# Where the adaLN modulation is multiplied: sums on VectorE or column groups on TensorE, and where ScalarE loads its root table

## The chip, the cores and the metric

One core of one Trainium2 chip. The metric is the device time of one execution in microseconds (us), as the median of several runs. Everything is f32.

## What is computed

A two-layer hybrid backbone works on 384 tokens: 128 context tokens and 256 latent ones, model width 1024. Each layer modulates a normalised input, runs three token mixers on it (A: grouped attention, B: latent attention, C: a gated recurrence), merges them with sigmoid gates, projects, and then runs a mixture of 16 experts. Both halves of a layer are scaled, shifted and gated by six vectors that come from a conditioning vector, one vector for the context and one for the latent tokens:

```python
def trunk_layer(x, cvec, ctx, lb, lp):
    mod = jax.nn.silu(cvec) @ w_mod + b_mod            # 1024 -> 6 * 1024
    sh1, sc1, g1, sh2, sc2, g2 = jnp.split(mod[..., None, :], 6, axis=-1)
    h = rms_norm(x, n1) * (1 + sc1) + sh1
    mix, ctx_out = token_mixer(h, ctx, lb, w_in, ...)
    x = x + g1 * mix
    h = rms_norm(x, n2) * (1 + sc2) + sh2
    x = x + g2 * hier_moe(h, wg, bg, we, be, e_gate, e_up, e_down)
    return x, ctx_out
```

The product `silu(c) @ w_mod` reads 6144 columns of 1024 weights in each layer, for two conditioning vectors (context and latent). This product is what the change is about.

## The kernel before

**Slabs.** All weights lie in HBM as slabs of 128 partitions x 4096 values (2 MB). One queue, SyncE's, loads them in one fixed order (`slab_order`) into a ring of four slots `sb_slabs` and three more slots in the arena for expert slabs (`slab_slots`). Ahead of each load SyncE waits until the slab that lay in the slot has been used; while it waits, everything behind it in the order waits too. A slab of `w_in`, of a branch or of the output projection is released by the matmul that closes it (a semaphore named `bank_full` and a number, since the matmul fills a PSUM bank).

**Modulation slabs.** `w_mod` makes twelve slabs of 512 columns in each layer, m0 to m11, 24 in all. In a slab the 1024 rows lie as eight pieces (k) of 128 partitions. The first four of layer 0 (m0 to m3) stand at the very start: `first_rows` multiplies a slab on TensorE, eight matmuls with N = 512, where piece k goes into the column group 32·(k % 4) of the array, so that a PSUM bank holds four partial row pairs; ScalarE copies the bank to SBUF (`first_copy`), and `first_turn` adds the four groups up and turns them into columns with four matmuls against a selection matrix (SEL).

**Sites.** The other 20 slabs are worked off at twelve named places (`GAPS`). On VectorE `gap` stands for `sum_modulation` (L1587, L1590): 16 operations over 128x512 values, one for each piece and conditioning vector, each multiplying by a per-partition scalar of `cv` and adding. On TensorE `gap` stands for `modulation` (L949): eight matmuls with N = 1 against a column of ones, which sum over the partitions and turn the result into columns. On VectorE `gap_done` then adds the bias into `mod` (L1598). In layer 0 the sites are kr, kc, qb (in the input projection, beside the keys and queries of mixers A and B), fb00, fb01, fb10, fb11 (in front of the two halves hh = 0 and 1 of mixer C), gc, g2, g5 (in the merges), o0, o1 (in the output projection); these take m4 to m11 of layer 0 and m0 to m3 of layer 1. Layer 1 has the eight sites fb00 to o0 for its m4 to m11. A modulation slab is released by its last VectorE operation (semaphore `mod_partial`).

**What sets the order.** It is written out by hand: each engine has its own program, in which the work and the waits stand in a fixed order. On TensorE the line L893 is the helper for all large products (`gemm`), L975 the head norms, L903 and L914 the norm of the input, L1187 the score products of mixer C. In the input projection the order is qr, kc, their head norms, then bwq (queries of B, 24 matmuls of 96 rows), bwkv (keys and values of B), then attention. In mixer C each half hh runs gates (fb), queries (qc), then three batches of 128 tokens (tt), shared by VectorE and GpSimd, with TensorE filling in merges of the other mixers. After it come eight merges of mixer C (j = 0 to 7, each a gate product of eight matmuls and a branch product of four; the gate's weights are slab g20 for j < 4 and g21 after), the output projection (j = 0 to 7, slabs o0 and o1), the norm, the router, and the experts, whose slabs eg, eu, ed follow in the same queue; the first three of them are loaded ahead (behind br2, g20 and g21).

**Norm and root.** For a norm, ScalarE squares the input (`squares_x`, L1329), TensorE sums the squares (L903), ScalarE takes the root (`root`, L1342), for which it loads another activation table first, and VectorE takes the reciprocal.

Of the kernel before, what the change touches and what calls it, by code (L numbers as in the profile page):

```python
# [22 lines left out]
ALU = mybir.AluOpType  # L23
# [3 lines left out]
P = 128  # L27
# [59 lines left out]
GAPS = [list(zip(("kr", "kc", "qb", "fb00", "fb01", "fb10", "fb11", "gc", "g2", "g5", "o0", "o1"),  # L87
                 [(0, i) for i in range(NEXT, NMOD)] + [(1, i) for i in range(NEXT)])),
        list(zip(("fb00", "fb01", "fb10", "fb11", "gc", "g2", "g5", "o0"), [(1, i) for i in range(NEXT, NMOD)]))]
# [10 lines left out]
def slab_order():  # L100

    out = [(0, f"m{i}", SLAB) for i in range(NEXT)]
    for l in range(DEPTH):
        for n, s in MIXER:
            out.append((l, n, s))
            if n in AHEAD:
                out.append((l, AHEAD[n], SLAB))
            out += [(ml, f"m{i}", SLAB) for gap, (ml, i) in GAPS[l] if LOADED_AFTER[gap] == n]
        out += [(l, n, SLAB) for n in EXPERT_SLABS[EXTRA:]]
# [38 lines left out]
def program(nc, A, known):  # L148
# [5 lines left out]
    with ExitStack() as ctx:  # L154
# [215 lines left out]
        def sums_in(flat):  # L370
            return flat.rearrange("p (g n) -> p g n", g=2)

        n_sums = 2 * 4 * P
        mixer_c = arena[:, o0 + 2 * BT * T:o0 + 2 * BT * T + n_sums]
        sums_of = {}
        for plan in GAPS:
            for gap, key in plan:
                if gap in ("kr", "kc", "qb"):
                    sums_of[key] = (early, sums_in(mixer_c))[key[1] % 2]
                elif gap[:2] == "fb":  # L380
                    i = int(gap[3])
                    sums_of[key] = sums_in(region[:, end - (2 - i) * n_sums:end - (1 - i) * n_sums])
                else:
                    i = ("gc", "g2", "g5", "o0", "o1").index(gap)
                    sums_of[key] = sums_in(region[:, 4 * T + (i % 4) * n_sums:4 * T + (i % 4 + 1) * n_sums])
# [489 lines left out]
        def _(pe):  # L875
# [42 lines left out]
            def first_rows(i):  # L918

                key = ("mr", i)  # L920
                ps, _ = take(key)
                pe.wait_ge(*loaded(0, f"m{i}"))
                w = W(0, f"m{i}").rearrange("p (k n) -> p k n", k=KT)
                for k in range(KT):
                    q = 32 * (k % 4)
                    mm = nc.tensor.matmul(ps[q:q + 32, :], lhsT=cv[:, 2 * k:2 * k + 32], rhs=w[:, k, :], start=(k < 4), stop=(k >= 4))
                mm.then_inc(*fills(key))

            def first_turn(i):

                key = ("mod", 0, i)
# [3 lines left out]
                pe.wait_ge(*freed_by(("mr", i)))  # L935
                for c in range(4):
                    mm = nc.tensor.matmul(ps[:, 2 * c:2 * c + 2], lhsT=early[:, i % 2, c * P:(c + 1) * P], rhs=con[:, SEL:SEL + 2], start=True, stop=True)
                mm.then_inc(*fills(key))

            def modulation(l, i):  # L940
# [12 lines left out]
            def gap(l, name):  # L953
                for n, key in GAPS[l]:
                    if n == name:
                        modulation(*key)
# [53 lines left out]
            first_rows(0)  # L1010
            first_rows(1)
            first_turn(0)
            norm(0, 1)
            first_rows(2)
            first_turn(1)
# [1117 lines left out]
```

## Time and profile before

| | |
|---|---|
| median of 3 runs | 1916.47 us (1911.09 to 1921.84) |
| profiled execution, own time | 1922.2 us |
| profiled execution, span | 1920.3 us |
| mean granted TensorE clock, share of 2.4 GHz | 0.945 |
| busy: TensorE / VectorE / ScalarE / GpSimd | 1716.0 / 984.2 / 339.9 / 352.8 us |
| chain that ended last: TensorE / DMA / VectorE | 77% / 9% / 7% |

All durations below are from the profiled execution. Times of a start count from the start of its span. A "record" is what the profiler writes for an instruction; for an f32 matmul it writes two, so that eight matmuls show as x16; some records can be missing. "Idle before" is the time for which the engine had stood still, and the name behind the arrow is what ended it. The granted clock is a mean over a stretch: the clock has two levels, 1.2 and 2.4 GHz, and 1.00 is the upper one.

### The profile page before, as it was taken

Reading aid. Unit: us, or ns where it says so; the run is one execution under the profiler, and the core shown is the slowest. Engines: PE = TensorE matmul, PEld = TensorE weight load, DVE = VectorE, ACT = ScalarE, POOL = GpSimd, SP = SyncE. Lnnn points to the kernel's source line nnn. Section 1 sums busy time; section 2 is a strip of 40 time slices with the busy share of each in tenths; the row PEclk is TensorE's granted clock in tenths of the full one; section 3 lists DMA queues with packets and bytes.
Section 4 is the critical chain, followed back from the end, with each engine's and each line's share of the span. In section 5 each row is a group of like instructions: output and inputs, shape, how many; then the busy total and the mean of one; then the engine's idle time right before and its main releaser. Section 6 shows DMA issues by size and latency. Waiting matters only on the chain.

```text
span 1920.3 us, 21005 instructions
## 1 busy us (share of the span) xinstructions
PE 1716.0 (89%) x8006; PEld 1014.9 (53%) x8006; DVE 984.2 (51%) x2072; ACT 339.9 (18%) x768; POOL 352.8 (18%) x454
## 2 busy tenths in 40 slices
PE   5997999899889979999869999998988998899983
PEld 2654656666556646454346465665665554544432
DVE  2586748868855640110045585788786652210103
ACT  2124510010010031110012461100100102211102
POOL 0000108707700000000000001582573000000000
PEclk8997999999999989999969999998998999899997
DMA  9242032042045436999931300411413443399992
GB/s 401 91 159 88 7 129 95 19 163 88 35 181 219 166 142 265 419 430 428 399 150 69 134 1 28 176 44 66 175 45 128 190 197 149 155 405 430 429 422 119
DMA packets 30204, 356.90 MB, mean 186 GB/s; under 512 B 4368, under 2 KB 5616, under 8 KB 8208
## 3 DMA queue, kind: packets, MB, share of 16 engines
q1 hardware_dynamic: 26416, 341.65, 43.6%
q0 software_dynamic: 2816, 7.51, 1.0%
q10 hardware_dynamic: 864, 6.29, 0.8%
q8 instruction: 69, 1.13, 0.2%
q14 instruction: 39, 0.32, 0.1%
HBM read 346.49 MB, written 11.04 MB: 186 GB/s over the span
## 4 chain that ended last, share of the span: by engine, by line
PE 77%; DMA 9%; DVE 7%; issue 5%; ACT 2%; SPq 0%; DVEq 0%; ACTq 0%; POOLq 0%
PE bank L893 43%; PE bank L549 10%; DMA sb_slabs<-in_W 5%; PE bank L1187 5%; PE bank L520 4%; PE bank L578 4%; PE bank L1036 2%; DMA sb_arena<-in_W 2%; PE bank L1145 2%; PE bank L949 2%; PE bank L1128 1%; DVE sb_arena L1590 1%; DMA sb_arena<-ybuf 1%; PE bank L1272 1%; DVE sb_arena L1566 1%
## 5 line engine op out<-in xcount | busy, mean ns | idle before, releaser
L893 PE MATMUL bank<-sb_arena,sb_slabs 128*128 128x384 f32 (+3 forms) x2016 | 695.4, 502 | 6.1 <-ACT sb_arena L1508 5.1
L893 PEld LDWEIGHTS bank<-sb_arena,sb_slabs 128*128 128x128 f32 (+2 forms) x2016 | 383.3, 194 | 275.6 <-issue 59.5
L1590 DVE SCALAR_TENSOR_TENSOR sb_arena<-sb_slabs,sb_cv,sb_arena 128x512 f32<-128x512 f32 x280 | 187.2, 745 | 0.0
L1942 POOL DMA_INDIRECT ybuf<-sb_arena,sb_idx x16 | 15.9, 991 | 837.0 <-ACT sb_arena L642 837.0
L549 PE MATMUL bank<-sb_slabs,sb_arena 128*64 128x512 f32 x544 | 154.3, 594 | 0.0
L549 PE MATMUL bank<-sb_arena 128*64 128x512 f32 x480 | 142.7, 602 | 12.6 <-DMA sb_arena<-in_W 7.9
L1187 PE MATMUL bank<-sb_arena 128*128 128x128 f32 x768 | 107.5, 287 | 34.3 <-issue 28.3
L1187 PEld LDWEIGHTS bank<-sb_arena 128*128 128x128 f32 x768 | 100.4, 199 | 54.4 <-issue 41.5
L520 PEld LDWEIGHTS bank<-sb_arena 128*128 128x128 f32 x768 | 91.5, 200 | 18.1 <-issue 11.4
L520 PE MATMUL bank<-sb_arena 128*128 128x128 f32 x768 | 94.5, 285 | 6.5 <-DVE sb_arena L675 6.5
L1566 DVE RECIPROCAL sb_arena<-sb_arena 128x384 f32<-128x384 f32 x22 | 56.1, 2549 | 82.3 <-ACT sb_arena L1342 82.3
L578 PE MATMUL bank<-sb_slabs,sb_arena 128*64 128x512 f32 x320 | 88.4, 607 | 2.4 <-issue 2.4
L549 PEld LDWEIGHTS bank<-sb_arena 128*64 128x64 f32 x480 | 46.6, 138 | 81.0 <-issue 81.0
L893 PE MATMUL bank<-sb_tmp,sb_slabs 128*128 128x384 f32 x256 | 84.0, 488 | 2.6 <-issue 2.6
L549 PEld LDWEIGHTS bank<-sb_slabs,sb_arena 128*64 128x64 f32 x544 | 48.4, 137 | 69.9 <-issue 69.9
L416 POOL TENSOR_TENSOR sb_arena<-sb_arena 64x256 f32<-64x256 f32 x84 | 74.6, 888 | 0.0
L702 DVE TENSOR_TENSOR sb_arena<-sb_arena,bank 128x512 f32<-128x512 f32 x16 | 11.0, 688 | 123.7 <-PE bank L549 123.7
L415 POOL TENSOR_TENSOR sb_arena<-sb_arena 64x256 f32<-64x256 f32 x84 | 68.7, 818 | 6.6
L1461 ACT ACTIVATE sb_arena<-bank 128x384 f32<-128x384 f32 x32 | 15.7, 491 | 304.6 <-PE bank L893 304.6
L416 DVE TENSOR_TENSOR sb_arena<-sb_arena 64x256 f32<-64x256 f32 x84 | 69.0, 822 | 0.0
L893 PEld LDWEIGHTS bank<-sb_tmp,sb_slabs 128*128 128x128 f32 x256 | 48.2, 190 | 36.1 <-issue 3.8
L712 DVE COPY sb_arena<-bank 128x512 f32<-128x512 f32 x16 | 11.1, 692 | 107.9 <-PE bank L578 107.9
(225 smaller groups left out, 2062.5 us busy)
## 6 DMA issues: line engine op xcount, KB each, us to landing
sb_slabs<-in_W SPq DMA_DIRECT2D x114, 2048.0 KB, 13.2
sb_arena<-in_W SPq DMA_DIRECT2D x42, 2048.0 KB, 17.5
sb_slabs<-in_W SPq DMA_DIRECT2D x6, 1024.0 KB, 7.5
sb_arena<-ybuf ACTq DMA_DIRECT2D x6, 1024.0 KB, 7.0
sb_slabs<-in_W SPq DMA_DIRECT2D x2, 1152.0 KB, 9.4
sb_xT<-in_xT SPq DMA_DIRECT2D x1, 1536.0 KB, 12.4
out_y<-sb_arena SPq DMA_DIRECT2D x2, 768.0 KB, 3.3
sb_con<-in_con SPq DMA_DIRECT2D x1, 833.0 KB, 4.6
```

The costliest lines, as they stand in the source:

```text
L415: E.tensor_tensor(halves(Ql[n][r], qs), halves(qd[r, :, cols], qs), halves(Pp[r], qs), ALU.mult)
L416: E.tensor_tensor(halves(Kl[n][r], ks), halves(Kg[r, :, cols], ks), halves(Rr[r], ks), ALU.mult).then_inc(*signal(f"lev_{tag}", (l, hh, tt ...
L520: mm = nc.tensor.matmul(ps[:, i * P:(i + 1) * P], lhsT=htok[:, t, c * P:(c + 1) * P], rhs=pick[:, p % 2, t, :], start=(t == 0), stop=(t == ...
L549: mm = nc.tensor.matmul(ps[half, :], lhsT=hg[:, k, half], rhs=w[i][:, k, :], start=(k == 0), stop=(k == KT - 1))
L578: mm = nc.tensor.matmul(ps[n][half, :], lhsT=actT[:, f, half], rhs=w[i][:, f, n * 512:(n + 1) * 512], start=(f == 0), stop=(f == FT - 1))
L893: mm = nc.tensor.matmul(out, lhsT=w, rhs=a, start=(i == 0), stop=(i == n - 1))
L949: mm = nc.tensor.matmul(ps[:, 2 * c + g:2 * c + g + 1], lhsT=sums_of[l, i][:, g, c * P:(c + 1) * P], rhs=con[:, ONES:ONES + 1], start=True ...
L1036: mm = nc.tensor.matmul(banks[c][:, 0:T], lhsT=tile(l, "qa", c)[:, k, :], rhs=hT[:, k, :], start=(k == 0), stop=(k == KT - 1))
L1145: mm = nc.tensor.matmul(ps[HD * i:HD * i + HD, 0:P], lhsT=v, rhs=probsT[:, u % 2, i, t * P:(t + 1) * P], start=(t == 0), stop=(t == len(ke ...
L1187: mm = nc.tensor.matmul(ps[:, d * P:(d + 1) * P], lhsT=kk, rhs=qq, start=True, stop=True)
L1566: step(V.reciprocal(std[:, s, :], std[:, s, :]))
L1590: ins = V.scalar_tensor_tensor(sums[:, g, 0:n], w[:, k, 0:n], cv[:, 2 * k + g:2 * k + g + 1], sums[:, g, 0:n], ALU.mult, ALU.add)
```

## The change

All 24 slabs take the way that the first four had. `mod_rows`, `mod_copy` and `mod_turn` replace `first_rows`, `first_copy` and `first_turn`, and `sum_modulation` is gone from VectorE. At each site TensorE now has two steps, `site_rows` (eight matmuls, N = 512, in four column groups) and, at a later place, `site_turn` (four matmuls, N = 2); ScalarE copies between them (`site_copy`), VectorE adds the bias (`site_add`). The copied rows lie in `early` (sites kr, kc, qb), in `QP` (fb sites; GpSimd and VectorE overwrite it in a half's batches, so GpSimd waits for the turn of fb01 or fb11 first), or in a part of `region`. A modulation slab is released by its rows on TensorE. Besides, `squares_x` issues a root of one column ahead of the squares, at all norms but the first, so that the root's table is loaded there.

```diff
@@ TensorE
-            def modulation(l, i):
+            def mod_turn(l, i):
...
-                pe.wait_ge(*made("mod_summed", (l, i)))
+                pe.wait_ge(*freed_by(("mr", l, i)))
                 for c in range(4):
-                    for g in range(2):
-                        mm = nc.tensor.matmul(ps[:, 2 * c + g:2 * c + g + 1], lhsT=sums_of[l, i][:, g, c * P:(c + 1) * P],
-                                              rhs=con[:, ONES:ONES + 1], start=True, stop=True)
+                    mm = nc.tensor.matmul(ps[:, 2 * c:2 * c + 2], lhsT=rows_of[l, i][:, c * P:(c + 1) * P], rhs=con[:, SEL:SEL + 2], start=True, stop=True)
...
-                gap(l, "kr")
+                site_rows(l, "kr")
...
                 for j in range(KT):
                     merge(l, 2, j)
                     if j == 2:
-                        gap(l, "gc")
+                        site_rows(l, "gc")
                     if j == 5:
-                        gap(l, "g2")
+                        site_turn(l, "gc")
+                        site_rows(l, "g2")
...
@@ ScalarE
+                if l or which == 2:
+                    col = 8 + 2 * l + which
+                    nc.scalar.activation(small[:, col:col + 1], eps[:, 0:1], ACT.Sqrt)
                 for k in range(KT):
...
+            def mod_copy(l, i):
+
+                key = ("mr", l, i)
                 sc.wait_ge(*full(key))
-                nc.scalar.activation(early[:, i % 2, :], held(key)[:, :], ACT.Copy).then_inc(*frees(key))
+                nc.scalar.activation(rows_of[l, i], held(key)[:, :], ACT.Copy).then_inc(*frees(key))
...
@@ VectorE
-            def sum_modulation(l, i):
...
-                gap(l, "kr")
                 r = rstd(("hn", l, "qr"))
...
-                gap_done(l, "kr")
-                gap(l, "kc")
                 ve.wait_ge(*freed_by(("qb", l, HEADS - 1)))
+                site_add(l, "kr")
...
-                gap(l, "qb")
-                gap_done(l, "kc")
+                site_add(l, "kc")
...
+                site_add(l, "o1")
                 V.tensor_reduce(rt[:, 160:160 + NE], held(key)[:, TT * NE:2 * TT * NE].rearrange("p (t n) -> p n t", t=TT), AX, ALU.add).then_inc(*frees(key))
...
@@ GpSimd
+                    if tt == 0:
+                        po.wait_ge(*full(("mod", *GAPS[l][f"fb{hh}1"])))
                     po.wait_ge(*made("fk_ready", (l, hh, 3)))
...
@@ SyncE
                     elif pn[0] == "m":
-                        if (pl, int(pn[1:])) < (0, NEXT):
-                            sp.wait_ge(*full(("mr", int(pn[1:]))))
-                        else:
-                            sp.wait_ge(*made("mod_summed", (pl, int(pn[1:]))))
+                        sp.wait_ge(*full(("mr", pl, int(pn[1:]))))
```

**TensorE in the front of layer 0**, from the last projection in front of bwq to the first scores of the attention. Before (`sb_con` x1 is the old turn, 96x384 bwq, 128x512 bwkv):

```order
L893 MATMUL bank<-sb_arena,sb_slabs 128x384 x8
L949 MATMUL bank<-sb_con,sb_arena 128x1 x8
L975 MATMUL bank<-sb_tmp,sb_con 128x384 x2
L893 MATMUL bank<-sb_arena,sb_slabs 96x384 x24
L949 MATMUL bank<-sb_con,sb_arena 128x1 x8
L893 MATMUL bank<-sb_arena,sb_slabs 128x512 x8
L893 MATMUL bank<-sb_slabs,sb_arena 128x512 x8
L949 MATMUL bank<-sb_con,sb_arena 128x1 x8
L893 MATMUL bank<-sb_arena 128x128 x2
```

and after (`sb_cv` 32x512 are a slab's rows, 128x2 its turn):

```order
L887 MATMUL bank<-sb_arena,sb_slabs 128x384 x8
L922 MATMUL bank<-sb_slabs,sb_cv 32x512 x8
L962 MATMUL bank<-sb_tmp,sb_con 128x384 x2
L887 MATMUL bank<-sb_arena,sb_slabs 96x384 x24
L934 MATMUL bank<-sb_con,sb_arena 128x2 x4
L922 MATMUL bank<-sb_slabs,sb_cv 32x512 x8
L887 MATMUL bank<-sb_arena,sb_slabs 128x512 x8
L887 MATMUL bank<-sb_slabs,sb_arena 128x512 x8
L934 MATMUL bank<-sb_con,sb_arena 128x2 x4
L922 MATMUL bank<-sb_slabs,sb_cv 32x512 x8
L887 MATMUL bank<-sb_arena 128x128 x2
```

The old turns of kr, kc and qb stood where their sums had to be done; now the rows stand at these places, and each turn one step later, that of qb behind this piece.

**TensorE in mixer C's merges and the output projection of layer 0.** Each merge is twelve matmuls `sb_arena,sb_slabs` 128x384, each step of the output projection eight `sb_tmp,sb_slabs`. Before:

```order
L893 MATMUL bank<-sb_arena,sb_slabs 128x384 x36
L949 MATMUL bank<-sb_con,sb_arena 128x1 x8
L893 MATMUL bank<-sb_arena,sb_slabs 128x384 x36
L949 MATMUL bank<-sb_con,sb_arena 128x1 x8
L893 MATMUL bank<-sb_arena,sb_slabs 128x384 x24
L893 MATMUL bank<-sb_tmp,sb_slabs 128x384 x16
L949 MATMUL bank<-sb_con,sb_arena 128x1 x8
L893 MATMUL bank<-sb_tmp,sb_slabs 128x384 x16
L949 MATMUL bank<-sb_con,sb_arena 128x1 x8
```

and after:

```order
L887 MATMUL bank<-sb_arena,sb_slabs 128x384 x36
L922 MATMUL bank<-sb_slabs,sb_cv 32x512 x8
L887 MATMUL bank<-sb_arena,sb_slabs 128x384 x36
L934 MATMUL bank<-sb_con,sb_arena 128x2 x4
L922 MATMUL bank<-sb_slabs,sb_cv 32x512 x8
L887 MATMUL bank<-sb_arena,sb_slabs 128x384 x24
L887 MATMUL bank<-sb_tmp,sb_slabs 128x384 x16
L934 MATMUL bank<-sb_con,sb_arena 128x2 x4
L922 MATMUL bank<-sb_slabs,sb_cv 32x512 x8
L887 MATMUL bank<-sb_tmp,sb_slabs 128x384 x16
```

The turn behind the third merge has become the rows of gc, and each later old turn a new turn and the next slab's rows.

**SyncE's queue of loads in layer 0**, from the state's output (`out_new_s`) to the loads around g21, with the semaphores that each waits for. Before; the fifth row is the modulation slab m0 of layer 1, then g21, then the expert slab eu0:

```order
L1966 DMA out_new_s<-sb_arena 128x512 [waits bank_free6]
L1971 DMA sb_arena<-in_W 128x4096
L1971 DMA sb_slabs<-in_W 128x4096 [waits bank_full6]
L1971 DMA sb_arena<-in_W 128x4096
L1971 DMA sb_slabs<-in_W 128x4096 [waits mod_partial]
L1971 DMA sb_slabs<-in_W 128x4096 [waits bank_full5]
L1971 DMA sb_arena<-in_W 128x4096 [waits dma_out]
L1971 DMA sb_slabs<-in_W 128x4096 [waits bank_full6]
```

and after, where m0 and g21 are the row with x2:

```order
L1949 DMA out_new_s<-sb_arena 128x512 [waits bank_free5]
L1954 DMA sb_arena<-in_W 128x4096
L1954 DMA sb_slabs<-in_W 128x4096 [waits bank_full5]
L1954 DMA sb_arena<-in_W 128x4096
L1954 DMA sb_slabs<-in_W 128x4096 [waits bank_full4] x2
L1954 DMA sb_arena<-in_W 128x4096 [waits dma_out]
```

The order of the loads is the same; m0, in the slot of the slab of site gc, waited for VectorE's sum (`mod_partial`) and waits now for TensorE (`bank_full4`), with g21 and eu0 behind it.

## Rows read from the trace of the kernel before

**Rows 1.** The page, chain that ended last, shares of the span by engine

```profile
PE 77%; DMA 9%; DVE 7%; issue 5%; ACT 2%; SPq 0%; DVEq 0%; ACTq 0%; POOLq 0%
```

**Rows 2.** In order of time, start: start, us, engine, line, out<-in, records [idle before]

```profile
21.39 3.64 PE L926 MATMUL bank<-sb_slabs,sb_cv 128*32 128x512 f32 x16 [4.76 <-DMA sb_slabs<-in_W]
...
33.55 1.92 PE L926 MATMUL bank<-sb_slabs,sb_cv 128*32 128x512 f32 x16
35.41 1.13 PE L914 MATMUL bank<-sb_arena,sb_con 128*128 128x96 f32 x8
36.37 1.87 PE L937 MATMUL bank<-sb_con,sb_arena 128*128 128x2 f32 x16
```

**Rows 3.** In order of time, front and attention of layer 0

```profile
112.66 1.54 PE L975 MATMUL bank<-sb_tmp,sb_con 128*128 128x384 f32 x4
115.16 18.53 PE L893 MATMUL bank<-sb_arena,sb_slabs 128*96 128x384 f32 x48 [0.97 <-DVE sb_arena L1637]
...
144.50 9.36 DVE L1590 SCALAR_TENSOR_TENSOR sb_arena<-sb_slabs,sb_cv,sb_arena 128x512 f32<-128x512 f32 x14
...
153.99 3.78 PE L893 MATMUL bank<-sb_slabs,sb_arena 128*128 128x512 f32 x4 [6.49 <-DVE sb_mod L1598]
...
159.76 1.14 PE L893 MATMUL bank<-sb_arena 64*128 64x128 f32 x8
...
232.92 20.87 PE L893 MATMUL bank<-sb_slabs,sb_arena 128*128 128x512 f32 x48
```

**Rows 4.** Stretches: us; PE, PEld, DVE, ACT, POOL busy; PEclk, DMA share, GB/s

```profile
116.00:134.00 18.00, 18.00 (x53) 9.00 (x52) 12.69 (x20) 4.51 (x10) 0.00 (x0) 0.86 0.46 175
...
150.00:160.00 10.00, 6.01 (x24) 3.94 (x26) 3.93 (x7) 0.60 (x1) 0.00 (x0) 0.66 0.52 190
```

**Rows 5.** In order of time, the same place of layer 1

```profile
1061.16 22.51 PE L893 MATMUL bank<-sb_arena,sb_slabs 128*96 128x384 f32 x64
1083.50 7.03 PE L893 MATMUL bank<-sb_slabs,sb_arena 128*128 128x512 f32 x16
1090.46 1.14 PE L893 MATMUL bank<-sb_arena 64*128 64x128 f32 x8
...
1159.43 11.00 PE L893 MATMUL bank<-sb_slabs,sb_arena 128*128 128x512 f32 x25
```

**Rows 6.** In order of time, half hh = 0 of mixer C, layer 0

```profile
289.70 1.13 PE L1187 MATMUL bank<-sb_arena 128*128 128x128 f32 x8 [1.48 <-DVE sb_arena L1772]
...
314.81 1.26 POOL L427 TENSOR_TENSOR sb_arena<-sb_arena 64x512 f32<-64x512 f32 x1
...
319.67 0.68 DVE L427 TENSOR_TENSOR sb_arena<-sb_arena 64x512 f32<-64x512 f32 x1
```

**Rows 7.** In order of time, merges of mixer C in layer 0

```profile
575.39 24.89 PE L893 MATMUL bank<-sb_arena,sb_slabs 128*128 128x384 f32 x72 [2.57 <-ACT sb_arena L1508]
...
588.64 0.81 SPq L1971 DMA_DIRECT2D sb_slabs<-in_W  x2
...
600.11 1.84 PE L949 MATMUL bank<-sb_con,sb_arena 128*128 128x1 f32 x16
...
601.81 10.57 PE L893 MATMUL bank<-sb_arena,sb_slabs 128*128 128x384 f32 x32
```

**Rows 8.** Stretch from these issues on, columns as in rows 4

```profile
588.64:600.14 11.50, 11.50 (x39) 6.73 (x37) 2.12 (x4) 0.98 (x2) 0.00 (x0) 1.00 0.91 366
```

**Rows 9.** The page, DMA issues: engine, operation, count, KB each, median us to landing

```profile
sb_slabs<-in_W SPq DMA_DIRECT2D x114, 2048.0 KB, 13.2
```

**Rows 10.** In order of time, first norm of layer 1 and second norm of layer 1

```profile
980.59 2.79 PE L903 MATMUL bank<-sb_tmp,sb_con 128*32 128x96 f32 x64 [4.36 <-DVE sb_xT L740]
...
982.06 1.28 ACT L1342 ACT_TABLE_LOAD   x1
...
1616.95 3.17 PE L903 MATMUL bank<-sb_tmp,sb_con 128*32 128x96 f32 x64 [0.70 <-ACT sb_tmp L1329]
...
1619.71 1.28 ACT L1342 ACT_TABLE_LOAD   x1
```

More of the change, by code:

```diff
@@ L107, in slab_order @@
                 out.append((l, AHEAD[n], SLAB))
-            out += [(ml, f"m{i}", SLAB) for gap, (ml, i) in GAPS[l] if LOADED_AFTER[gap] == n]
+            out += [(ml, f"m{i}", SLAB) for site, (ml, i) in GAPS[l].items() if LOADED_AFTER[site] == n]
         out += [(l, n, SLAB) for n in EXPERT_SLABS[EXTRA:]]
@@ L367, in program @@
         fill = {(hh, tt): [(hh, j) for j in range(3 * tt, min(3 * tt + 3, KT))] for hh, tt in batches}
[L370 to L375, printed above, removed]
-        for plan in GAPS:
[L377 to L382, printed above, removed]
-                else:
-                    i = ("gc", "g2", "g5", "o0", "o1").index(gap)
-                    sums_of[key] = sums_in(region[:, 4 * T + (i % 4) * n_sums:4 * T + (i % 4 + 1) * n_sums])
+        rows_of = {(0, i): early[:, i % 2, :] for i in range(NEXT)}
+        for plan in GAPS:
+            for site, key in plan.items():
+                if site in ("kr", "kc", "qb"):
+                    rows_of[key] = early[:, key[1] % 2, :]
+                elif site[:2] == "fb":
+                    rows_of[key] = QP[:, int(site[3]), :, :].rearrange("p a n -> p (a n)")
+                else:
+                    rows_of[key] = region[:, 4 * T:4 * T + 4 * P]
         FILL_STEPS = {3: (0, 1, 2, 3, 5), 2: (0, 2, 4)}
@@ L916, in norm_spread, with mod_rows @@
                 mm.then_inc(*fills(("nb", l, which)))
[L918 to L931, printed above, removed]
+            def mod_rows(l, i):
+                key = ("mr", l, i)
                 ps, reader = take(key)
@@ L934, in first_turn @@
                     pe.wait_ge(*reader)
-                pe.wait_ge(*freed_by(("mr", i)))
-                for c in range(4):
-                    mm = nc.tensor.matmul(ps[:, 2 * c:2 * c + 2], lhsT=early[:, i % 2, c * P:(c + 1) * P], rhs=con[:, SEL:SEL + 2], start=True, stop=True)
+                pe.wait_ge(*loaded(l, f"m{i}"))
+                w = W(l, f"m{i}").rearrange("p (k n) -> p k n", k=KT)
+                for k in range(KT):
+                    q = 32 * (k % 4)
+                    mm = nc.tensor.matmul(ps[q:q + 32, :], lhsT=cv[:, 2 * k:2 * k + 32], rhs=w[:, k, :],
+                                          start=(k < 4), stop=(k >= 4))
                 mm.then_inc(*fills(key))
-            def modulation(l, i):
+            def mod_turn(l, i):
                 key = ("mod", l, i)
@@ L1366, in _ @@
             nc.scalar.activation(lbw[:, 2:4, :], lbw[:, 0:2, :], ACT.Exp).then_inc(*signal("lbexp", 0))
-            first_copy(0)
-            first_copy(1)
+            mod_copy(0, 0)
+            mod_copy(0, 1)
             squares_x(0, 1)
-            first_copy(2)
-            first_copy(3)
+            for i in (2, 3):
+                sc.wait_ge(*full(("mod", 0, i - 2)))
+                mod_copy(0, i)
             for l in range(DEPTH):
@@ L1534, in _ @@
                 sc.wait_ge(dma_out, 16 * (5 * l + 5))
+                if "o1" in GAPS[l]:
+                    sc.wait_ge(*full(("mod", *GAPS[l]["o1"])))
                 for t in range(TT):
@@ L1599, in modulation, with site_add @@
                                 par[:, l, BM + 4 * i:BM + 4 * i + 4].unsqueeze(2).broadcast_to([P, 4, 2]), ALU.add).then_inc(*frees(("mod", l, i)))
-            def gap(l, name):
-                for n, key in GAPS[l]:
-                    if n == name:
-                        sum_modulation(*key)
-            def gap_done(l, name):
-                for n, key in GAPS[l]:
-                    if n == name:
-                        modulation(*key)
+            def site_add(l, site):
+                if site in GAPS[l]:
+                    modulation(*GAPS[l][site])
             def norm(l, which):
@@ L1800, in _ @@
                             place(n)
+                            if tt == 0 and n == 0:
+                                site_add(l, f"fb{hh}1")
                             if n in FILL_READ[len(fill[hh, tt])]:
```

118 lines of the change are left out of this document (59 added, 59 removed).

## The prediction

> **What bounds the kernel now.** I read the chain that ended last first: TensorE holds 77% of it, VectorE 7% [rows 1]. So VectorE's sums cost time only where TensorE waits for them, and what the change gives TensorE to do costs in full wherever TensorE does not wait. I then went through the program in order of time, at each place of an old sum or turn. At the start four slabs already go the new way, which prices it [rows 2]. The front of layer 0 has three sums, and three of its rows name VectorE or a sagging clock [rows 3, 4]; layer 1 has the same code there without a sum, so it stands as the model [rows 5]. The four batches of mixer C are shared by three engines [rows 6]. In the merges TensorE runs without a gap [rows 7], and a DMA view and the page's median show when the slabs land that it needs next [rows 8, 9]. The two norms show the table loads [rows 10].
>
> **Prices.** A slab's rows took 35.41 − 33.55 = 1.86 us at full clock, 3.64 at the low clock after a wait [rows 2]; the turn into a column 1.87 us for two, 0.93 for one [rows 2]. Together 2.8 us of TensorE. The old turn alone took 601.81 − 600.11 = 1.70 [rows 7]. So each of the 20 slabs adds 1.1 us to TensorE where nothing covers it, against some 10 us of VectorE (14 of a sum's 16 operations took 9.36 [rows 3]), which are worth what TensorE waited for them.
>
> **A. Front and attention of layer 0: −14.4.** Before, bwq starts at 115.16 after 0.97 us of waiting for a normalised piece (L1637) that was queued behind the kr sum; without that it starts where the matmul before it ends, 112.66 + 1.54 = 114.20 [rows 3] (the rows of kr, 1.86, stand where the old turn, 1.84, stood). Then 6.49 us of waiting at 153.99: the bank that the product needs is freed by L1598, the add behind the qb sum of 144.50 to 153.86 [rows 3]. bwq itself takes 18.53 us, in layer 1 22.51 for it and 16 more matmuls, which take 7.03, so 15.5. Layer 0 runs it at a granted clock of 0.86, and in the stretch with the 6.49 us of waiting it is 0.66, means over the levels of 1.2 and 2.4 GHz [rows 3 to 5]. Layer 1 goes from bwq to the first scores in 1090.46 − 1061.16 = 29.3 us [rows 5]. The new layer 0 adds two turns and two rows, 2 × 2.79 = 5.6: scores at 114.2 + 29.3 + 5.6 = 149.1 instead of 159.76, **−10.7**. The attention takes 232.92 − 159.76 = 73.2 us in layer 0 and 1159.43 − 1090.46 = 69.0 in layer 1 [rows 3, 5]; with the turn of qb about 69.5, **−3.7**. Of this the waits (0.97 + 6.49) are the sure part, the clock the unsure one.
>
> **B. The batches of mixer C: +1.** Per half layer, up to the first batch: before two old turns, 2 × 1.70, and 1.48 us of waiting for VectorE's L1772 (289.70 [rows 6]), which stood behind two sums and two adds, 4.88 in all; after, two rows and two turns, 5.6. That is +0.7, four times +2.7 if nothing hides it. VectorE's chain ends the batch (319.67 + 0.68 = 320.35 against GpSimd's 316.07 [rows 6]), loses its adds ahead of it, and TensorE then waits for it anyway, so part is hidden. I take **+1**; the ends are +4 (with the low clock in some) and −4 (1 us each, below the 1.48 that its L1772 costs now). GpSimd's new wait is for the turn of the second slab (its rows lie in the buffer that GpSimd overwrites); behind it stands GpSimd's whole half of the batch. The turn follows the first matmuls of the batch, with which GpSimd used to start: at most 1.13 + 0.93 = 2.1 us later [rows 2, 6]. Its 320.35 − 316.07 = 4.3 us of slack cover that; without them it would cost up to 2.1 each time.
>
> **C. Merges and output projection: +6.8.** TensorE does not stop here [rows 7], so its additions count: the rows of gc instead of the old turn +0.15, then for g2, g5 and o0 2.78 − 1.70 = +1.08 each, 3.4 a layer. The turn of o0 and the rows of o1 stand before the norm, where TensorE waits for ScalarE's squares (0.70 at 1616.95 [rows 10]); I take nothing for these. VectorE's sums here ended nobody's wait.
>
> **D. A new stall in the merges: +11.8.** What is moved here is a release. The slot of the modulation slab of the site gc (m11, in layer 1 m8) was given back by VectorE's last sum; now by the rows, and these stand on TensorE behind the third merge. SyncE has one queue in order, and behind that wait stand three slabs: the next modulation slab, g21, and the expert slab eu0. Before they were issued at 588.64 [rows 7]. After, only when the rows end, T (about 602 on before's scale, 600.11 + 1.86). The fourth merge covers 24 matmuls, 24 × 10.57 / 32 = 7.9 us [rows 7], and then TensorE needs g21, the second in the queue. In the 11.5 us from 588.64 to 600.14, 366 GB/s make 4.2 MB, two slabs, at 0.91 of the DMA engines [rows 8]; the median slab lands 13.2 us from its issue [rows 9]. So the wait is 11.5 − 7.9 = 3.6 to 13.2 − 7.9 = 5.3; I take 4.4. After waits TensorE runs on at a low clock: 3.78 us for four matmuls at 153.99 where 48 took 20.87, so 1.74 for four [rows 3]; after 2.57 of waiting 72 matmuls took 24.89 against 72 × 0.33 = 23.8 [rows 7]. 1.5 us for this. 5.9 a layer, **+11.8**; ends 2 × 3.6 = 7 and 2 × 7.3 = 15.
>
> **E. Table load ahead of the squares: 0.** In layer 1's first norm the load ends at 982.06 + 1.28 = 983.34, the matmuls that the root reads at 980.59 + 2.79 = 983.38: it is hidden already. In the second norm it ends at 1620.99 and the matmuls at 1616.95 + 3.17 = 1620.12, so 0.9 at most is gained there [rows 10], and in layer 0 the turn and rows ahead of that norm give it back. The final norm is taken like the first. The Trainium skill (ScalarE: Activation LUTs, What ACT_TABLE_LOAD costs) gives 2.66 us for a switch, load and drain; by it four loads taken off the path would be an estimate of 10.6 us, and the sum −5.2 instead of +5.4. The trace does not bear it out here: the load takes 1.28 and stands beside the norm's matmuls.
>
> **F. Routing: +0.2.** The add of o1 stands in VectorE's chain in front of the expert choice of layer 0. Such an add with its hand-over took 153.99 − 153.86 = 0.13 [rows 3]; I take 0.2. The copies of the rows on ScalarE cost nothing: its share of the chain is 2% [rows 1], and each turn stands a merge or a projection behind its copy. The experts follow and only shift.
>
> **Sum**: −14.4 + 1 + 6.8 + 11.8 + 0 + 0.2 = **+5.4** on the profiled execution's own 1922.2 us: 1927.6. That execution is 5.7 us above the median of the three runs, 1916.5, so the forecast by the median is **1922**.
>
> **Rivals.** R1, **no stall**: g21 is there in time, because the modulation slab and g21 are not served one behind the other or the merge order leaves more than 7.9 us. Against it: the queue is in order and the need is counted in matmuls. Then +5.4 − 11.8 = −6.4: **1910**. R2, **slower**: TensorE keeps its low clock in the front of layer 0. The model of layer 1 holds bwq at 15.5 and the attention at 69; if layer 0's clock is low there for a reason other than the waits, bwq stays 18.5 and the attention 73.2, A shrinks by 3.0 + 3.7, and the sum is +12.1: **1929**. It decides once more than 4.2 of these 6.7 us stay away. For it: 18.53 comes before the 6.49 wait, not after it. Against: a wait of 0.97 stands in front of it. R3, **faster**: VectorE's relief shows in full, each batch starting without its 1.48 us (−5.9 instead of +1), and there is no stall: +5.4 − 6.9 − 11.8 = −13.3: **1903**. For it: VectorE is the engine that ends the batches; against: it needs two things at once. That the change does not do what it says, that is, that the four column groups run one after another, would make a slab's rows 16 × 20.87 / 48 = 7.0 us; 1.86 excludes it [rows 2, 3].
>
> **How the numbers follow.** Forecast 0.55, R1 0.12, R2 0.20, R3 0.13. A measurement of this kernel tells about 0.5% (9.6 us) from no change: 1907 and 1926 are the limits. The forecast lies within, with 0.05 of its 0.55 above; R1 within; R2 above; R3 below. So faster 0.13, same 0.62, slower 0.25. The range: D's and B's ends together move the forecast by −9.8 and +6.2, so 1912 to 1928; with R1 (1910) and R2 (1929) and some 2 to 3 us of the runs' own scatter it becomes 1908 to 1932, and leaves out R3 and little else.
>
> **What would show it.** Right for A: no wait on L1598 before the scores, bwq in about 15.5, attention about 69. Right for D: TensorE idle 3.6 to 5.3 us for a slab four merges into mixer C, in both layers, SyncE issuing three slabs together when the rows of gc end. Right for C: 2.8 us between the merges in place of 1.70. Wrong if the merges have no gap (R1), if bwq keeps 18.5 (R2), if the batches end earlier by over 1 us each (R3), or if some other slab of the 20, whose release also moved from VectorE to TensorE, comes late.

## The result, and the profile after

| | before | after |
|---|---|---|
| median (12 runs each) | 1916.87 us | 1926.53 us |
| lowest to highest | 1911.09 to 1921.84 | 1921.73 to 1930.55 |
| ratio, 95% interval | | 1.0050 (1.0038 to 1.0061) |
| profiled execution, own time / span | 1922.2 / 1920.3 | 1924.9 / 1923.1 |
| chain that ended last: TensorE / VectorE / DMA | 77 / 7 / 9% | 80 / 3 / 10% |

The changed kernel is slower by 0.5%, +9.6 us with the interval 7.3 to 11.7. The forecast was 1922, +5.4; the time lies within the range of 1908 to 1932. The two profiled executions show only +2.7, since that of before lies 5.3 above the median of its 12 runs and that of after 1.6 below. So each kernel was profiled once more (before_again, after_again, below), and the stages are read from both pairs. The spans of the pairs differ by 5.9 us in the mean, not by 9.6, so the table shows the places; the sizes come from the experiments. A stage runs from the first TensorE instruction of one place to that of the next:

| us | before | again | after | again |
|---|---|---|---|---|
| layer 0, start to first scores | 159.8 | 154.6 | 146.4 | 146.5 |
| attention | 73.2 | 73.1 | 70.9 | 69.4 |
| mixers up to the output projection | 410.9 | 410.7 | 418.5 | 419.9 |
| output projection | 46.7 | 46.7 | 49.7 | 49.7 |
| second norm up to the router | 8.3 | 8.3 | 5.8 | 5.8 |
| router, experts | 281.8 | 280.7 | 278.8 | 279.5 |
| layer 1, norm to first scores | 109.9 | 108.4 | 111.3 | 111.4 |
| attention | 69.0 | 69.2 | 69.4 | 70.8 |
| mixers up to the output projection | 411.7 | 411.7 | 420.0 | 418.8 |
| output projection | 45.8 | 45.8 | 48.0 | 48.0 |
| second norm up to the router | 8.8 | 9.2 | 8.0 | 8.4 |
| router, experts | 281.0 | 281.8 | 282.2 | 281.3 |

The shape is the forecast one: the front of layer 0 gains, the mixers and the output projection of both layers lose. The second norm of layer 0 gains too, which I had not expected.

The front of layer 0 after, in order of time (start, us, engine, line, out<-in, records, idle before and its releaser), from the last projection to the first scores and on to the end of the attention:

```profile
108.41 1.93 PE L922 MATMUL bank<-sb_slabs,sb_cv 128*32 128x512 f32 x16
110.26 1.56 PE L962 MATMUL bank<-sb_tmp,sb_con 128*128 128x384 f32 x4
111.66 15.64 PE L887 MATMUL bank<-sb_arena,sb_slabs 128*96 128x384 f32 x48
...
146.44 1.14 PE L887 MATMUL bank<-sb_arena 64*128 64x128 f32 x8
149.61 0.69 PE L1117 MATMUL bank<-sb_con,sb_tmp 128*128 128x128 f32 x2 [2.03 <-DVE sb_tmp L1712]
...
217.35 2.84 PE L887 MATMUL bank<-sb_slabs,sb_arena 128*128 128x512 f32 x6
```

Beside [rows 3], bwq starts without a wait and takes 15.64 us instead of 18.53, and the wait of 6.49 for L1598 is gone. What is left is a wait of 2.03 us for VectorE's first softmax values; it stood there before too (1.83 us), layer 1 has it as well (2.00 us in all traces), and it matters below.

The merges of mixer C in layer 0 after, in order of time, TensorE and SyncE's issues:

```profile
558.37 25.15 PE L887 MATMUL bank<-sb_arena,sb_slabs 128*128 128x384 f32 x72 [2.57 <-ACT sb_arena L1521]
...
583.46 1.92 PE L922 MATMUL bank<-sb_slabs,sb_cv 128*32 128x512 f32 x16
...
585.31 8.01 PE L887 MATMUL bank<-sb_arena,sb_slabs 128*128 128x384 f32 x24
585.44 0.81 SPq L1954 DMA_DIRECT2D sb_slabs<-in_W  x2
...
598.01 18.24 PE L887 MATMUL bank<-sb_arena,sb_slabs 128*128 128x384 f32 x48 [4.69 <-DMA sb_slabs<-in_W]
...
616.08 0.95 PE L934 MATMUL bank<-sb_con,sb_arena 128*128 128x2 f32 x8
...
616.96 1.92 PE L922 MATMUL bank<-sb_slabs,sb_cv 128*32 128x512 f32 x16
...
618.82 15.75 PE L887 MATMUL bank<-sb_arena,sb_slabs 128*128 128x384 f32 x48
```

Read from the third line on. The rows of gc end at 585.31; at 585.44 SyncE issues the two slabs that had waited for them. TensorE has work for one more merge, 8 us, then stands 4.69 us for g21, which is in at 598.0, 12.2 us after its own issue. The three loads that were issued together land one behind the other; this is the line of the view of SyncE's issues from 585.3 to 586.8 us (the slab of the modulation, g21, eu0):

```profile
DMA to landing us min/median/max: 7.7/12.2/16.5
```

Then 48 matmuls take 18.24 us where the same 48 take 15.75 a little later. The granted clock of the same stretches (us; busy PE, PEld, DVE, ACT, POOL; PEclk, DMA share, GB/s) tells the second part:

```profile
585.31:593.30 7.99, 7.99 (x28) 4.47 (x24) 0.00 (x0) 1.09 (x2) 0.00 (x0) 1.00 0.88 332
593.30:598.00 4.70, 0.02 (x1) 0.00 (x0) 1.12 (x2) 0.00 (x0) 0.00 (x0) 0.81 1.03 439
598.00:616.00 18.00, 17.99 (x48) 10.46 (x49) 1.11 (x2) 0.98 (x2) 0.00 (x0) 0.86 0.48 204
618.80:634.50 15.70, 15.70 (x52) 9.04 (x48) 1.28 (x3) 1.58 (x3) 0.00 (x0) 1.00 0.37 134
```

While TensorE stands, the DMA engines are busy throughout (share 1.03, 439 GB/s): the transfer is under way, and what came late is its issue. After the wait the clock is 0.86, a mean of the levels of 1.2 and 2.4 GHz. Layer 1 has the same picture (same view, layer 1):

```profile
1532.56 18.59 PE L887 MATMUL bank<-sb_arena,sb_slabs 128*128 128x384 f32 x48 [4.66 <-DMA sb_slabs<-in_W]
```

The first batch of mixer C in layer 0 after, with the last instructions of GpSimd and VectorE:

```profile
273.80 1.16 PE L1180 MATMUL bank<-sb_arena 128*128 128x128 f32 x8
...
274.79 0.95 PE L934 MATMUL bank<-sb_con,sb_arena 128*128 128x2 f32 x8
...
300.82 1.46 POOL L421 TENSOR_TENSOR sb_arena<-sb_arena 64x512 f32<-64x512 f32 x1
...
303.88 0.68 DVE L421 TENSOR_TENSOR sb_arena<-sb_arena 64x512 f32<-64x512 f32 x1
304.65 0.63 PE L1194 MATMUL bank<-sb_con,sb_arena 128*128 128x128 f32 x4 [1.91 <-issue]
```

From the first to the last line it is 30.85 us; before, 289.70 to the like product at 320.45, 30.75. GpSimd starts later and ends at 302.28, still 2.3 us before VectorE. The wait of 1.48 in front of the batch is gone [rows 6], and this batch is no shorter for it.

And the second norm of layer 0, before (L903 sums the squares, L1272 is the router):

```profile
690.54 2.27 PE L903 MATMUL bank<-sb_tmp,sb_con 128*32 128x96 f32 x64
...
694.96 2.00 PE L914 MATMUL bank<-sb_arena,sb_con 128*128 128x96 f32 x8 [2.16 <-DVE sb_arena L1574]
698.82 8.17 PE L1272 MATMUL bank<-sb_arena,sb_par 128*32 128x384 f32 x16 [1.85 <-ACT sb_arena L1525]
```

and after:

```profile
683.76 1.92 PE L922 MATMUL bank<-sb_slabs,sb_cv 128*32 128x512 f32 x16
...
685.50 1.51 PE L897 MATMUL bank<-sb_tmp,sb_con 128*32 128x96 f32 x64
...
688.36 1.10 PE L908 MATMUL bank<-sb_arena,sb_con 128*128 128x96 f32 x8 [1.34 <-DVE sb_arena L1596]
...
691.31 7.02 PE L1274 MATMUL bank<-sb_arena,sb_par 128*32 128x384 f32 x16 [1.85 <-ACT sb_arena L1544]
```

With the rows of o1 right in front of the norm, the sums of squares take 1.51 us instead of 2.27 and the product L908 1.10 instead of 2.00. TensorE also waits less in the norm (1.34 instead of 2.16); that is the early root, since alone_root has the 1.34 without these rows, and c_early 2.08 with them. The router's product (8.17 and 7.02) shows nothing of the change: in layer 0 it took 7.02 to 7.09 in alone_a and alone_b too, whose norm is the old one, and 7.89 in gc_early, whose norm is the new one.

### The profile page after: what moved, and what is told of

Same layout as the page of the kernel before. It is cut to its first block, busy times and chain, and to the rows that moved or that the text cites. A ratio compares the mean times of both kernels' runs of the same rounds, so it can differ in the third digit from the quotient of the medians.

```text
span 1923.1 us, 21048 instructions
## 1 busy us (share of the span) xinstructions
PE 1725.3 (90%) x8166; PEld 1002.8 (52%) x8166; DVE 773.7 (40%) x1752; ACT 352.3 (18%) x792; POOL 351.1 (18%) x454
## 4 chain that ended last, share of the span: by engine, by line
PE 80%; DMA 10%; issue 4%; DVE 3%; ACT 1%; SPq 0%; DVEq 0%; ACTq 0%; POOLq 0%
PE bank L887 44%; PE bank L543 10%; DMA sb_slabs<-in_W 7%; PE bank L1180 5%; PE bank L514 4%; PE bank L572 4%; PE bank L1023 2%; DMA sb_arena<-in_W 2%; PE bank L922 2%; PE bank L1134 2%; PE bank L1117 1%; PE bank L934 1%; PE bank L962 1%; DMA sb_arena<-ybuf 1%; PE bank L1274 1%
## 5 line engine op out<-in xcount | busy, mean ns | idle before, releaser
L887 PE MATMUL bank<-sb_arena,sb_slabs 128*128 128x384 f32 (+3 forms) x2016 | 696.8, 503 | 14.5 <-DMA sb_slabs<-in_W 9.3
L543 PEld LDWEIGHTS bank<-sb_slabs,sb_arena 128*64 128x64 f32 x544 | 48.5, 137 | 69.9 <-issue 69.9
L1743 DVE TENSOR_TENSOR sb_arena<-bank,sb_arena 128x384 f32<-128x384 f32 x32 | 17.8, 557 | 153.3 <-PE bank L887 129.9
L409 POOL TENSOR_TENSOR sb_arena<-sb_arena 64x256 f32<-64x256 f32 x84 | 69.5, 827 | 6.6
L1473 ACT ACTIVATE sb_arena<-bank 128x384 f32<-128x384 f32 x32 | 15.7, 491 | 297.3 <-PE bank L887 297.3
L1783 DVE COPY_PREDICATED sb_arena<-sb_lmask,bank 128x512 f32<-128x512 uint8 x84 | 61.2, 729 | 12.3 <-PE bank L1180 9.9
L922 PE MATMUL bank<-sb_slabs,sb_cv 128*32 128x512 f32 x384 | 49.2, 633 | 18.3 <-DMA sb_slabs<-in_W 18.3
```

Source lines behind the costliest of these rows:

```text
L409: E.tensor_tensor(halves(Ql[n][r], qs), halves(qd[r, :, cols], qs), halves(Pp[r], qs), ALU.mult)
L543: mm = nc.tensor.matmul(ps[half, :], lhsT=hg[:, k, half], rhs=w[i][:, k, :], start=(k == 0), stop=(k == KT - 1))
L887: mm = nc.tensor.matmul(out, lhsT=w, rhs=a, start=(i == 0), stop=(i == n - 1))
L1783: V.copy_predicated(Am[:, :, :], lmask[:, n - 1, :].unsqueeze(1).broadcast_to([P, 4, P]), v).then_inc(*frees(key))
```

## The experiments

### The change in parts

Four kernels do one part of the change each on the kernel before. For the first three, each site is looked up in a list; sites in it go the new way, all others the old one (the old functions and their places are kept beside the new ones).

```diff
+ON_PE = ("kr", "kc", "qb")
...
             def site_rows(l, site):
-                if site in GAPS[l]:
+                if site in GAPS[l] and site in ON_PE:
                     mod_rows(*GAPS[l][site])
...
+            def gap(l, site):
+                if site in GAPS[l] and site not in ON_PE:
+                    modulation(*GAPS[l][site])
```

**alone_a**: the list above, no early root.

> The kernel before with only the three slabs of the sites kr, kc and qb (layer 0's front) as rows and turns on TensorE; all others stay sums on VectorE, no early root. My theory (the waits of 0.97 and 6.49 us go and the low clock of the front goes with them): -14.4 us, bwq in 15.5 us, attention in about 69.5. Rival (the low clock in the front belongs to the one profiled execution, which was 5.7 us above the median, and only the waits and VectorE's place in the chain are won): -8 to -10 against the median.

Measured: ratio 0.9943 (0.9924 to 0.9962), −10.9 us (−14.6 to −7.3). The gain is there; 14.4 lies just in the interval, and the rival's 8 to 10 too. Its trace has bwq at 15.64 us and no wait in front of it; its attention takes 72.2 us, not 69.5. Its granted clock in front of the attention and at its start:

```profile
112.00:134.00 22.00, 22.00 (x82) 10.86 (x81) 8.80 (x8) 8.23 (x16) 0.00 (x0) 1.00 0.48 174
134.00:150.00 16.00, 14.18 (x57) 6.36 (x55) 5.73 (x10) 8.63 (x16) 0.00 (x0) 1.00 0.69 262
150.00:160.00 10.00, 9.79 (x52) 6.61 (x52) 7.65 (x31) 5.39 (x18) 0.00 (x0) 0.66 0.88 377
```

In front of the scores the clock is now at its upper level throughout, but after the wait of 2.03 us for the softmax it is 0.66 all the same. Layer 1, the model for the 69.5, has this wait and a low clock behind it too, already in the kernel before (TensorE in order of time, then the stretch behind the wait):

```profile
1093.61 0.84 PE L1128 MATMUL bank<-sb_con,sb_tmp 128*128 128x128 f32 x2 [2.00 <-DVE sb_tmp L1716]
```

```profile
1094.00:1104.00 10.00, 9.35 (x59) 5.39 (x59) 8.58 (x33) 6.80 (x24) 0.00 (x0) 0.85 0.32 138
```

How long the low clock lasts differs between executions: over the fourteen traces of this document layer 1's attention, whose code no kernel changes, took 69.0 to 70.8 us, 69.9 in the mean. The prediction's 69.0, from one trace, is the short end of this.

**alone_b**: the list is ("fb00", "fb01", "fb10", "fb11"); GpSimd waits for the turn.

> The kernel before with only the eight slabs of the fb sites (four per layer, in front of mixer C's halves) as rows and turns on TensorE. My theory (TensorE gets 5.6 us where it had 4.88 with the wait, part of it hidden): +1, between 0 and +2.7. Rival (VectorE bounds these batches, so its relief shows in full): -5.9.

Measured: 1.0020 (1.0004 to 1.0035), +3.8 us. The mixers were shorter in the trace (409.8 and 410.0 against 410.9 and 411.7), the experts of layer 1 longer (285.6 against 281.0 and 281.8). These do not fit together, so a second run follows.

> The kernel with only the fb sites on TensorE once more: the first time it came out at +3.8 us (0.8 to 6.7) although its trace showed mixer C shorter by 1.1 and 1.7 us; the trace had 1.6 us more in layer 1's attention and 4.5 more in the experts of layer 1. My theory (these two are scatter between executions): mixer C again shorter by 1 to 2 us in each layer, the attention and the experts as in the kernel before, the time 0 to +3. Rival (the experts of layer 1 come later because of the change): 285 us there again, +4 or more.

Measured: 1.0008 (0.9996 to 1.0021), +1.5 us. The experts of layer 1 now took 281.3 us, so the 285.6 was scatter of one execution; the mixers took 409.7 and 408.8. The rival of −5.9 is excluded by both intervals. Where the 3 to 4 us that the mixers gain in the traces go is not settled. The intervals of the two runs (0.8 to 6.7 and −0.8 to 4.0 us) say that the part gains at most 0.8 us and costs at most a few.

**alone_c**: the list is ("gc", "g2", "g5", "o0", "o1").

> The kernel before with only the nine slabs of the sites gc, g2, g5, o0, o1 (merges and output projection) as rows and turns on TensorE. My theory (2.8 us of TensorE a slab where it never waits, and g21 late behind the rows of gc in both layers): 6.8 + 11.8 + 0.2 = +19, with a wait for a slab of 3.6 to 5.3 us in each layer. Rival (no stall): +7. Rival (the stall alone costs only its idle time, no clock after it): about +16.

Measured: 1.0107 (1.0085 to 1.0129), +20.5 us (16.3 to 24.7). The wait for g21 in layer 0 was 4.75 us, and 48 matmuls behind it took 17.92; in layer 1 they were 4.72 and 18.52. Both rivals lie below the interval, that without a stall far outside, that without the clock just outside.

**alone_root**: an empty list, and the root of one column ahead of the squares.

> The kernel before with only the root of one column ahead of the squares at all norms but the first. My theory (the load stood beside the norm's matmuls already): 0, at most 1 us of gain in the second norm of each layer. Rival (each of the four loads was on the path with its drain): -10.6.

Measured: 0.9981 (0.9968 to 0.9994), −3.6 us (−6.1 to −1.2). The second norm of layer 0 in its trace (ScalarE and TensorE):

```profile
687.02 0.20 ACT L1374 ACTIVATE sb_small<-sb_eps 128x1 f32<-128x1 f32 x1 [47.17 <-PE bank L905]
...
687.13 3.40 ACT L1379 ACTIVATE sb_tmp<-sb_xT 128x384 f32<-128x384 f32 x8
688.59 2.36 PE L915 MATMUL bank<-sb_tmp,sb_con 128*32 128x96 f32 x64
...
691.02 0.34 ACT L1392 ACTIVATE sb_arena<-bank,sb_eps 128x96 f32<-128x96 f32 x1 [0.49 <-PE bank L915]
```

The root starts 0.07 us after the matmuls end (688.59 + 2.36 = 690.95); before it started 0.88 after them, at 693.69 against 690.54 + 2.27. So each second norm gains some 0.8 (norm to router 8.28 to 7.45 in layer 0, 8.75 and 9.18 to 8.28 in layer 1), 1.6 in all. The remaining 2 of the 3.6 are not located; the interval reaches down to 1.2. The Trainium skill (ScalarE: Activation LUTs, What ACT_TABLE_LOAD costs) gives 2.66 us for a switch, which for four would be an estimate of 10.6. The measurement excludes that here: in the second norms 0.9 of the load's 1.28 us stood behind the matmuls, in layer 1's first norm none of it [rows 10].

**Do the parts add up?** −10.9 + 2.7 (the mean of 3.8 and 1.5) + 20.5 − 3.6 = +8.7, measured +9.6 for all. They do, within the intervals of the parts.

### The late release

**gc_early**: the changed kernel with the rows of gc and their copy two merges earlier.

```diff
                 for j in range(KT):
                     merge(l, 2, j)
-                    if j == 2:
+                    if j == 0:
                         site_rows(l, "gc")
...
-                    if j == 2:
+                    if j == 0:
                         site_copy(l, "gc")
```

> The changed kernel with the rows of gc and their copy behind the first merge of mixer C instead of the third, nothing else; SyncE's three slabs are then issued two merges earlier. My theory (the wait for g21 and the low clock behind it are the price of the late release): no wait for a slab in the merges, 2 x 5.9 = 11.8 us less than the changed kernel by my sizes, 2 x (4.7 + 2.6) = 14.6 by the changed kernel's trace. Rival (the merges wait for the DMA's throughput, whenever the slabs are issued): the wait moves to another slab and the time is the same.

Measured: 0.9963 (0.9950 to 0.9975) against the kernel before, so 0.9963 / 1.0050 = 0.9913 against the changed kernel, −16.7 us; the two intervals leave some 3 us on either side, so the 14.6 from the changed kernel's trace is within and the 11.8 is not. Its merges run in one piece, and no slab is waited for in either layer (order of time, layer 0):

```profile
564.45 9.67 PE L887 MATMUL bank<-sb_arena,sb_slabs 128*128 128x384 f32 x24 [2.56 <-ACT sb_arena L1521]
574.05 1.92 PE L922 MATMUL bank<-sb_slabs,sb_cv 128*32 128x512 f32 x16
575.90 38.97 PE L887 MATMUL bank<-sb_arena,sb_slabs 128*128 128x384 f32 x120
614.71 0.95 PE L934 MATMUL bank<-sb_con,sb_arena 128*128 128x2 f32 x8
```

The stall was the release's place. The rival (throughput of the DMA) falls: the same bytes, asked for two merges earlier, are in time.

**c_early**: the same two lines in alone_c, so that the stall and the added TensorE work come apart.

> The kernel before with the nine slabs of gc, g2, g5, o0, o1 as rows and turns on TensorE, and the rows of gc behind the first merge instead of the third. It has the added TensorE work of these sites without the late release. My theory (work 6.8 + 0.2, stall all of the rest): +7 against the kernel before, no wait for a slab in the merges. Rival (some of the work is given back at the second norm, where TensorE comes warm from the rows of o1 and runs the router's products faster, as the changed kernel's trace has it, some 2 us in layer 0): +4 to +5.

Measured: 1.0029 (1.0015 to 1.0042), +5.6 us (2.9 to 8.1), no wait for a slab in the merges. So the work of these nine slabs costs 5.6 and the late release 20.5 − 5.6 = 14.9, some 5 us either way by the intervals. The traces say the same more sharply: from the start of mixer C's merges to the output projection alone_c takes 77.0 and 77.8 us in the two layers, this kernel 69.8 and 70.0, together 15.0 less (before: 68.5 and 68.7). Both expectations lie in the interval. Of the rival, from the first sum of squares to the router the second norm of layer 0 took 6.54 us against 8.28; but the rows of o1 also put this start off. From ScalarE's first square, which does not wait for the rows, it is 8.96 against 9.85, so 0.9 us are given back and not 2, and the router's product shows none of it (6.92 here, 6.9 to 8.2 in the kernels without these rows).

**queue**: the changed kernel with one slab's place in SyncE's order changed.

```diff
-                "gc": "g11", "g2": "g20", "g5": "g21", "o0": "o0", "o1": "o1"}
+                "gc": "g11", "g2": "g21", "g5": "g21", "o0": "o0", "o1": "o1"}
```

> The changed kernel with the modulation slab of site g2 loaded behind g21 and eu0 instead of in front of g21; the rows of gc stay behind the third merge. g21 is then the first slab in the queue behind the release, and should land some 6 us earlier. My theory (g21 is late because it is second behind the blocked queue): no wait or one under 1 us, -10 to -14 us against the changed kernel. Rival (the slabs that are issued together share the DMA engines, so the place in the queue tells nothing): g21 as late as before, no gain.

Measured: 1.0075 (1.0056 to 1.0093), 4.8 us above the changed kernel's 1.0050, some 4 either way, where a gain of 10 to 14 was expected. In its trace (order of time, TensorE in layer 0; then SyncE's issues):

```profile
586.29 23.71 PE L887 MATMUL bank<-sb_arena,sb_slabs 128*128 128x384 f32 x72
609.84 0.95 PE L934 MATMUL bank<-sb_con,sb_arena 128*128 128x2 f32 x8
610.72 1.93 PE L922 MATMUL bank<-sb_slabs,sb_cv 128*32 128x512 f32 x16
612.58 15.75 PE L887 MATMUL bank<-sb_arena,sb_slabs 128*128 128x384 f32 x48
636.07 12.02 PE L887 MATMUL bank<-sb_tmp,sb_slabs 128*128 128x384 f32 x32 [7.75 <-DMA sb_slabs<-in_W]
```

```profile
628.35 1.28 SPq L1954 DMA_DIRECT2D sb_slabs<-in_W  x3
```

The theory holds for g21: as the first slab of the queue it lands 7.8 us after its issue and is in time, and the 72 matmuls behind the rows of gc run without a gap. The time was not won, because my expectation looked at one slab only. The slots are dealt out in the order of the queue, so o0 now got the slot of br2, the slab of mixer C's branch products, which is released by the last merge, at 628.33: it is issued at 628.35 and TensorE waits 7.75 us for it. A wait for a slab of 7.9 stands in layer 1 too.

### Two second profiles

> The kernel before once more, for a second profile. My theory: the same waits at 115 and 154 us and bwq again at a low clock, about 18.5 us, and the attention again about 73. Rival (the low clock is an accident of the first profile): bwq in about 15.5 to 16, attention nearer to 70, and the whole about 5 us shorter.

Measured: own time 1916.6. The start of bwq and the wait behind the qb sum, in order of time:

```profile
113.09 15.69 PE L893 MATMUL bank<-sb_arena,sb_slabs 128*96 128x384 f32 x48 [0.97 <-DVE sb_arena L1637]
...
149.07 3.78 PE L893 MATMUL bank<-sb_slabs,sb_arena 128*128 128x512 f32 x4 [6.49 <-DVE sb_mod L1598]
```

Both waits are there to the hundredth, 0.97 and 6.49, but bwq took 15.69 us, at full clock, so the waits belong to the kernel and the low clock does not follow from them each time. It is the rule, though: of seven traces with the old front (before, this one, alone_b twice, alone_c, c_early, alone_root) six have 18.3 to 18.5 and this one alone 15.7. Two of the rival's signs came in this trace (bwq near 15.7, the whole 5.6 us shorter), its third did not: the attention is 73.1 to 73.2 in all seven. By the seven together the low clock is no accident of the first profile, and the wait of 6.5 us in front of the long attention is in every one.

> The changed kernel once more, for a second profile. My theory: stage by stage within 1 us of the first profile up to the experts; the wait for g21 again 4.7 us. If the two profiles differ by some us, the stage in which they do is the place of the scatter between executions.

Measured: own time 1925.4. The waits for slabs in the merges sum to 9.5 us (9.3 in the first profile), the front to 146.5. The stages differ by up to 1.5 us (attention 69.4 against 70.9, mixers 419.9 against 418.5): the attention starts with the same wait of 2.03 and regains the full clock some us earlier or later.

### The parts that gain

**a_root**: the list ("kr", "kc", "qb") and the early root.

> The kernel before with the three slabs of kr, kc, qb on TensorE and the root's table loaded ahead of the squares: the two parts that gained alone. If parts add up: -10.9 - 3.6 = -14.5 us against the kernel before. Rival (the two meet in the same waits): about -11.

Measured: median 1902.91, ratio 0.9914 (0.9894 to 0.9934), −16.5 us. The interval, −20.4 to −12.7, holds the sum of the two parts, −14.5, and leaves out the rival's −11; this is faster than both kernels.

**a_b_root**: the fb sites in the list as well.

> The same with the fb sites' slabs on TensorE too. By the difference to the run before it in the same comparison the fb sites are priced once more. My theory: 0 to +3 us against it. Rival (VectorE bounds the batches): -3 to -6.

Measured: median 1900.55, 0.9915 (0.9891 to 0.9938): no difference to a_root by the ratio. With six runs each the difference of the two is known to some 4 us, so this excludes neither +3 nor −3; what speaks against a gain are the two runs of alone_b.

## Why the prediction was right, point by point

The sum said +5.4, measured +9.6: the sign, the places and the order of the terms held; A, D and E were each off by some 3 us.

- **A, −14.4; measured −10.9 (−14.6 to −7.3) alone, and −16.5 + 3.6 = −12.9 beside the early root.** The mechanism held: both waits gone, bwq in 15.64. From the start of bwq to the first scores the prediction had 29.3 + 5.6 = 34.9 us, and all seven traces with the new front have 34.8, where those with the old one have 44.3 to 44.6 (before_again 41.5). The front's −10.7 held as well: over the seven traces with the old front and the seven with the new one the means to the first scores are 158.3 and 147.2, −11.2. Mis-sized was the attention, −3.7: it goes from 73.15 to a mean of 71.2 over the same traces (69.4 to 72.2), −1.9. The model was at fault by its size: layer 1's attention has the wait of 2 us for its first softmax and the low clock behind it as well, took 69.0 in the one trace that was read and 69.9 in the mean of fourteen, and the turn of qb was counted as 0.5 where a turn takes 0.9; that makes 70.8. R2 was this in part for the attention; for bwq it fell.
- **B, +1; measured +3.8 and +1.5.** Within its ends. The step that GpSimd's new wait is covered by its slack held: it ends 2.3 us before VectorE. R3 fell: both intervals leave out −5.9, and the batch that was read takes 30.85 us against 30.75, whether VectorE is free ahead of it or not. How the mixers can be 3 to 4 us shorter in the traces of alone_b and the time not, stays open.
- **C, +6.8 (with F +7); measured +5.6.** TensorE's turns and rows cost what their rows said (0.88 and 1.85 from start to start, where [rows 2] gave 0.93 and 1.86). What I had left out gave some back: the rows of o1, taken as hidden, put the norm's sums of squares off by 0.9 us, but the sums and the product behind them run faster after them, so that the way from the first square to the router is 0.9 us shorter in c_early.
- **D, +11.8; measured 14.9.** The wait was sized well, 4.69 and 4.66 us where I had 4.4 between 3.6 and 5.3, and the step behind it, that g21 is served after the slab in front of it, is what the landings show (7.7, 12.2 and 16.5 us). The term for the clock after it was too small: 18.24 − 15.75 = 2.5 and 18.59 − 15.75 = 2.8 instead of 1.5. I had read it from rows after a wait of 2.57 us [rows 7] and from four matmuls after 6.49 [rows 3]. By the trace it is 4.69 + 4.66 + 2.5 + 2.8 = 14.7, which fits the 14.9. R1, no stall, is excluded.
- **E, 0; measured −3.6 (−6.1 to −1.2).** The bound for one norm was right, 0.9 [rows 10]. What failed is that layer 0 gives it back: in the changed kernel too, with the turn and the rows in front, the root starts right behind the sums of squares, and both second norms gain some 0.8. That is 1.6 by the trace; the other 2 us are not located.
- **Sum of the errors**, by the times of the parts alone: A +3.5, B +1.7, C −1.4, D +3.1, E −3.6, together +3.3 of the 4.2 that are missing; the rest lies within the parts' intervals. That they partly cancel is luck; what made the forecast hold was D, without which the sum would have been −6.4. gc_early is that kernel without the stall, and it was measured at −7.1 (−9.6 to −4.8).

## What to carry to other kernels

When work moves from one engine to another, its place in the program is also the place at which its input buffer is released. Follow that release through the queue that waits for it, to the buffer that is needed next: here two lines that issue the work two merges earlier gave back 15 to 17 us of a change that looked like a question of engine time. Then do a change in parts: of four parts of this one, two gain 16.5 us together, one costs at most a few us, and the last costs 20, of which 15 are the late release.

## What the runs showed of the hardware

- After a wait of 4.7 us TensorE ran 48 matmuls of 128x384 at a mean granted clock of 0.86 (the levels are 1.2 and 2.4 GHz), 2.5 and 2.8 us more than at the upper level; over the six such waits of after, after_again and alone_c it was 2.2 to 2.8. A wait of 0.6 to 1 us was followed by a low clock in six of seven traces (bwq 18.3 to 18.5 us) and not in the seventh (15.69 after 0.97), and I did not find what was different there. After the wait of 2.56 or 2.57 us in front of mixer C's merges 72 matmuls took 24.87 to 25.15 us in most traces and 23.46 in two places (queue in layer 0, alone_b_again in layer 1).
- The experts of layer 1, with the DMA at 415 to 430 GB/s from 1700 to 1850 us in the kernel before, took 281 to 282.6 us in most traces and 285 to 286 in three (alone_b, alone_c, queue), the same code at the same place; a run of alone_b had 281.3 the next time. A few us between two profiled executions are no difference between two kernels.
